# Where the copies of the key and value caches are issued: spread over most weight loads, or in groups of five in the mixers of the second block

**Trace summary.** One profiled execution on the slowest core, in us unless ns is written; L12 is line 12 of the kernel. 1 busy time (PEld: TensorE's weight loads), 2 busy tenths in 40 slices (PEclk: granted clock), 3 DMA queues, 4 the chain that ended last, 5 costly groups with the idle time before them and its releaser, 6 DMA issues.

```text
span 3320.6 us, 41617 instructions; the slowest of 8 cores (3256.1 to 3320.6 us)
## 1 busy us (share of the span) xinstructions
PE 2074.7 (62%) x12559; PEld 1134.1 (34%) x12701; DVE 1704.2 (51%) x2925; ACT 1323.0 (40%) x2657; POOL 389.2 (12%) x726
## 2 busy tenths in 40 slices
PE   1025645977846789863724299826675666799816
PEld 1012222433424334332212144315444356644415
DVE  0009675838242586577593885615243422295515
ACT  0013524737323476533433285604343411275504
POOL 2001000313000021000000021202000012121102
PEclk9996766988968699885856599966866656699957
DMA  9777130999999377641699266598622476654495
GB/s 136 87 79 137 40 98 13 186 198 183 188 153 182 69 190 251 171 160 51 81 22 169 73 211 209 140 104 225 201 58 99 121 256 242 224 188 163 115 65 187
DMA packets 244962, 474.97 MB, mean 143 GB/s; under 512 B 114953, under 2 KB 185675, under 8 KB 218609
## 3 DMA queue, kind: packets, MB, share of 16 engines
q1 hardware_dynamic: 129097, 400.17, 49.6%
q0 software_dynamic: 112624, 66.62, 16.1%
q10 hardware_dynamic: 3024, 5.51, 0.4%
HBM read 501.51 MB, written 156.33 MB: 198 GB/s over the span
## 4 chain that ended last, share of the span: by engine, by line
PE 26%; DVE 22%; issue 16%; DMA 15%; SPq 9%; another core or an unknown queue 5%; ACT 4%; DVEq 1%; POOL 1%; ACTq 0%; POOLq 0%
PE ps L1587 7%; DVE ffn_P_c0t L1702 7%; DMA wslot<-wsc 6%; PE ps L1019 6%; DMA od_S_cst<-c 4%; DVE ffn_P_act L1711 3%; SPq L1540 3%; SPq L1079 2%; PE ps L1037 2%; DVE ev_P_cc L1389 2%; PE ps L2001 2%; DMA p_kv<-od_P_kvs 1%; SPq L447 1%; DMA ffn_S_stg<-sffn 1%
## 5 line engine op out<-in xcount | busy, mean ns | idle before, releaser
L1019 PE MATMUL ps<-hT,wslot 128*128 128x512 bf16 (+1 forms) x4675 | 924.0, 359 | 111.9 <-DMA wslot<-wsc 52.3
L1019 PEld LDWEIGHTS ps<-hT,wslot 128*128 128x128 bf16 x4760 | 448.3, 102 | 576.9 <-issue 147.4
L1587 PE MATMUL ps<-ffn_P_act,wslot 128*128 128x512 bf16 x1381 | 335.4, 397 | 87.6 <-DVE ffn_P_act L1711 67.6
L1389 DVE SCALAR_TENSOR_TENSOR ev_P_cc<-ev_P_ub,cbp,ev_P_cc 128x512 f32<-128x512 f32 x480 | 325.6, 741 | 0.5
L1662 ACT ACTIVATE ffn_P_c0t<-ps,ffnp 128x512 f32<-128x512 f32 x352 | 277.3, 788 | 89.8 <-DVE ffn_P_act L1711 89.8
L974 DVE TENSOR_TENSOR yT_P<-yT_P,rstd_post 128x512 f32<-128x512 f32 x128 | 86.1, 683 | 428.8 <-ACT rstd_post L924 428.8
L1705 DVE SCALAR_TENSOR_TENSOR ffn_P_c0t<-ffn_P_up,ffnp,ffn_P_c0t 128x512 f32<-128x512 f32 x352 | 264.4, 751 | 36.9 <-DVE ffn_P_c0t L1702 0.5
L1702 DVE SCALAR_TENSOR_TENSOR ffn_P_c0t<-ffn_P_up,ffnp,ffn_P_c0t 128x512 f32<-128x512 f32 x352 | 262.2, 745 | 29.5 <-POOL ffn_P_up L1558 21.8
L938 DVE SCALAR_TENSOR_TENSOR hT<-xT,gains,rstd_pre 128x512 bf16<-128x512 f32 x128 | 86.2, 746 | 330.9 <-ACT rstd_pre L924 330.9
L1587 PEld LDWEIGHTS ps<-ffn_P_act,wslot 128*128 128x128 bf16 x1408 | 141.5, 101 | 274.4 <-issue 125.3
L1659 ACT COPY ffn_P_up<-ps 128x512 f32<-128x512 f32 x352 | 206.6, 587 | 11.4 <-PE ps L1019 11.4
(11 more groups left out here) (313 smaller groups left out, 2881.7 us busy)
## 6 DMA issues: line engine op xcount, KB each, us to landing
wslot<-wsc SPq DMA_DIRECT2D x165, 1024.0 KB, 8.6
s_kv<-c SPq DMA_DIRECT2D x128, 510.0 KB, 8.0
wslot<-wsc SPq DMA_DIRECT2D x80, 704.0 KB, 7.1
od_S_cst<-c SPq DMA_DIRECT2D x16, 2048.0 KB, 9.9
wsc<-w_up POOLq DMA_DIRECT2D x44, 512.0 KB, 139.5
od_S_cst<-c SPq DMA_DIRECT2D x16, 1024.0 KB, 6.5
s_kv<-c SPq DMA_DIRECT2D x32, 504.0 KB, 17.0
wslot<-wsc SPq DMA_DIRECT2D x25, 512.0 KB, 9.8
```

The source lines that it names most:

```text
L1019: mm = pe.e.matmul(ps[0:M, 0:T], lhsT=w[:, k, col0:col0 + M], rhs=N.hT[:, k, 0:T], start=(k == 0), stop=(k == 7))
L1389: ins = dve.e.scalar_tensor_tensor(out=cc, in0=uj, scalar=N.cbp[:, c, j:j + 1], in1=cc, op0=ALU.mult, op1=ALU.add)
L1587: mm = pe.e.matmul(N.down[o][:, 0:T], lhsT=w[:, j, :], rhs=B.act[:, j, :], start=(j == 0), stop=(j == 21))
```

**Timings so far.**

| | us |
|---|---|
| median of 3 runs | 3322.76 (3308.15 to 3341.53) |
| the profiled execution's own time | 3322.13 |
| its span (slowest core, 2) | 3320.6 |
| PE busy | 2074.7 (62%) |
| DVE busy | 1704.2 (51%) |
| ACT busy | 1323.0 (40%) |
| first and last start of a copy | 617.2 and 2975.2 |

**Reference program.**

```python
kv_full = jnp.concatenate([kv_bufs[g].astype(kv_g.dtype), kv_g], axis=1)
...
new_bufs.append(kv_full[:, -min(window, kv_full.shape[1]):])   # window 128, 512, 2048
```

**Modification.** The copies are no longer tied to each weight load. A table, made once from the list of weight loads, says how many pieces are due by a load: 5 more behind each load in the even and odd mixers of P2 and P3, 2 more behind each in the even mixer of S, none in feed-forward stages and none in the first block. By the order of the stages that is 80 pieces in the even mixers of P2 and P3, 16 in that of S, and the last 80 in the odd mixers of P2 (45) and P3 (35).

```diff
+def copy_upto():
+
+    share = {("P", "even"): 5, ("S", "even"): 2, ("P", "odd"): 5}
+    upto, n = {}, 0
+    for i, (place, name) in enumerate(WPLAN):
+        if place in STAGES[8:]:
+            n += share.get((place[0], place[2]), 0)
+            upto[i] = n
+    return upto
+
+
+COPY_UPTO = copy_upto()
...
         sp.e.dma_start(out=N.wslots[j % NSLOT][:, 0:n], in_=N.wsc[N.bidx[N.plan[j]], :, 0:n]).then_inc(*N.ld_w[j % NSLOT].up(j, 16))
-        if j >= 24:
-            sp_copy_piece(N, sp, -(-len(COPY_PIECES) * (j - 23) // 210))
+    sp_copy_piece(N, sp, COPY_UPTO.get(i, 0))
```

**Forecast.** It took the fullness of the DMA engines where each copy stands as what matters: 3322.76 us less 67 us of gains plus 44 us of losses gave 3300 us, with 3232 to 3370 us in 8 of 10 cases.

**After the run.** The kernel now needs 3.1% more time.

The changed kernel took 3425.36 us (median of 4 runs, 3409.82 to 3430.38) beside 3327.55 us before (median of 4, 3308.15 to 3341.53): a ratio of 1.0311 with a 95% interval of 1.0272 to 1.035, slower by about 98 us.

What follows compares the result with a forecast made beforehand.

Steps and rivals of the forecast that it cites:

- A copy costs about 2.1 us of all engines.: SyncE's queue: at 243 GB/s a 510 KB copy costs about 2.1 us of all DMA engines, five cost 10.7 us.
- The first block gives 35 us.: First block, where DMA is full while weights are cast: about 75 copies leave, and 35 us are taken back.
- The sample's feed-forward of layer 0 gives 20 us.: Sample feed-forward, layer 0: 124 us at DMA share 0.93, against 108 us in layer 1 without copies; gain 20 us.
- The wait of 24.96 us in a feed-forward stage of P3, the last prompt group, mostly goes, 12 us.: P3 feed-forward, at 2145 us: the wait should mostly go, but part only moves idle time; gain 12 us.
- The odd prompt mixers lose 12 us each.: Odd prompt stages: each early weight load stands behind 10.7 us of copies; loss 12 us per stage, 24 us together.
- The last even prompt mixer and the sample's start lose 20 us.: Up to 25 copies ahead of the scattered store, up to 15 ahead of the sample stage's weights; loss 20 us together.
- The strongest way to the slower side, 3365 us,: One mixer's copy backlog reaches the next stage's weights (32 us, two borders); first block gives nothing, VectorE setting its pace.

**Why the prediction was wrong.**

It forecast 3300 us, 67 us of gains less 44 us of losses; the kernel went from 3327.55 to 3425.36 us. On the average core the gains came, 74 us, and the losses were 155. The main cause is that groups of five copies were put ahead of a scattered store of 4-byte elements (p_conv_b) on SyncE's in-order queue. SyncE was held at this store for 116 us on average over the cores instead of 70 (147 on the slowest core), TensorE waited 75 us instead of 11 for the sample stage's first weights, and the two even mixers around that border, the last prompt group's and the sample's, lost 86 us. With the store left out of both kernels, the groups of copies cost these two mixers only 16 us; with it left out and the copies staying, the changed kernel took 0.993 of the time before instead of 1.0311.

- **A copy costs about 2.1 us of all engines.** The number came true, by luck. It is the average of the whole queue before, where the copies themselves took 1.24 us (median; mean 1.69 on core 2). In the changed kernel they took 2.14 us (mean 2.29 on core 7). Spread one or two at a time over the second block they took 1.69 (core 0): the closer the copies stood, the dearer they were, and why is not shown.
- **The first block gives 35 us.** Right: 36.5 on the mean core, and 40 with the copies merely spread over the second block. DMA was full there and stayed full; what it no longer moved was copies.
- **The sample's feed-forward of layer 0 gives 20 us.** Right as a mean of the cores: 20.3. With the copies spread over these stages too it took 30 us more instead, so copies do cost time there. The size was in part luck: the two rows compared, 124 and 108 us, start late in their stages, and on that core the whole stages took 147 and 150 us. The sum also left out 8.7 us that the sample's odd mixer gained and 8.9 of the last feed-forward stages.
- **The wait of 24.96 us in a feed-forward stage of P3, the last prompt group, mostly goes, 12 us.** Wrong: the feed-forward 0 stages of P2 and P3 took 264.4 and 264.7 us together, and on core 7 the chain has 42.24 us for a weight slot in the same place, with no copy in the stage. The stage took 131 us on four of the eight cores before and on five after. Copies are not needed for this wait. What causes it stays open.
- **The odd prompt mixers lose 12 us each.** They lost 32.1 and 36.8 us. The mechanism, weights behind 10.7 us of copies, was there (34 and 25 us in the chain), but it was only part of it, because the step looked at one queue. The store of new keys and values goes by another queue through the same 16 engines and has only two staging buffers. With copies beside it VectorE waited for it 23 us in the mixer of P2 and 51 in that of P3 (means of the cores), not 7 and 15. With the copies moved behind the projection weights P2's mixer still took 158.6 us; with four buffers as well it took 133.6, less than the 138.1 before. Four buffers with the copies left in place were not run. P3's mixer still took 177.4, with 32 us of waits for weights. The Trainium skill ("DMA: Bandwidth & Descriptors", section "Queues, rings and completion order") says that each DMA engine takes turns between the queues at the grain of a packet. The trace shows the delay that such turns would give: in P2's mixer it was 3.7 to 10.1 us from the issue of a tile's store to the end of its last row before (core 2), and 15.5 to 23.2 after (core 7). It does not show the turns themselves.
- **The last even prompt mixer and the sample's start lose 20 us.** This is the step that failed most: it measured 85.9 us. The prediction saw both things, up to 25 copies ahead of the scattered store and up to 15 behind it, but put 20 us on both together, though 25 pieces at its own 2.1 us are 53 us ahead of a store that already held the queue. The hold grew by 46 us on average over the cores. Leaving just these 25 out brought it back to 73 us, took 71 us off the two stages beside a run with the copies on the same chip (47 beside the first profile), and took 2.2% off the whole time.
- **The strongest way to the slower side, 3365 us,** had the backlog but gave up the first block's gain. That gain came, and the time was still 60 us longer: the range was too narrow on this side, because both losses were sized by a part of the copies' own time on the engines, with nothing for the slow store and the staging buffers that stand behind or beside them.

Open: how much of the remaining 39 us at the even border is due to the 15 copies behind the store, and why this border took 17 to 24 us longer in two other sets of runs of the same code, half of it or more on two of the eight cores.

**What to carry to other kernels.**

Before bulk transfers are moved to a stretch where the DMA engines look idle, list what stands behind them in the same queue, and what shares the engines from another queue: a slow scattered store or a two-buffer staging multiplies their cost. At the border of the even mixers the copies cost 16 us without the store and 86 with it. Spread thinly, the same copies outside the cast-bound first block gained half a per cent; in fives they lost 3%. And when a wait is taken away, look for the next one in the same stage: here the wait for staging buffers grew from 23 to 28 us when the one for weights was gone.

**What the runs showed of the hardware.**

- The same copy is dearer in a group: packets of 32,640 bytes, DRAM to DRAM, took 1.24 us (median, core 2) at most one piece per weight load, 2.14 us (core 7) in groups of five, and 1.69 us (core 0) at one or two per load in the second block alone.
- A store of 61 KB in 4-byte elements held the issuing engine for 51 to 84 us with pieces one at a time ahead of it, for 54 to 90 with its group of 25 left out and for 103 to 147 with it (the 8 cores of one execution each). It is 24.5 us of two stages even in the kernel before, and leaving it out there gave 1.15%.
- A stage with a DMA share of 0.71 over its whole length lost time to DMA (32 us as a mean of the cores): the share is an average, and it was at 0.8 or more in the first 27 of its 40 slices, until the backlog was gone.
